# State-space chunks: the next chunk's front part moved ahead of the product block on TensorE

**Trace summary.** How to read it: one execution, slowest core, us unless ns; L and a number is a source line. 1 busy time by engine, 2 the same in 40 slices (tenths; PEclk the granted TensorE clock), 3 DMA queues, 4 the chain that set the end, 5 groups by cost and what they waited for, 6 DMA issues and landing times.

```text
span 2637.0 us, 49565 instructions
## 1 busy us (share of the span) xinstructions
PE 2564.6 (97%) x17637; PEld 2440.9 (93%) x17637; DVE 1604.4 (61%) x2589; ACT 954.3 (36%) x1797; POOL 334.0 (13%) x323
## 2 busy tenths in 40 slices
PE   7999999999999999999979999989999999999997
PEld 6888888888879999999979999989999999999997
DVE  4656765766675666566654451386556655776775
ACT  4443433433342545454452112342222222111333
POOL 0222222322231101010200002100000000000210
PEclk8999999999999999999979999999999999999999
DMA  6543443434433131313145434422222224222223
GB/s 138 96 111 77 101 103 82 108 85 106 84 77 62 37 97 35 100 34 87 49 160 193 166 118 133 138 81 71 75 75 75 75 75 166 95 100 76 76 62 113
DMA packets 341852, 249.72 MB, mean 95 GB/s; under 512 B 118868, under 2 KB 311208, under 8 KB 341672
## 3 DMA queue, kind: packets, MB, share of 16 engines
q1 hardware_dynamic: 341672, 247.37, 34.2%
HBM read 182.21 MB, written 65.10 MB: 94 GB/s over the span
## 4 chain that ended last, share of the span: by engine, by line
PE 87%; issue 5%; DVE 3%; ACT 2%; DMA 1%; POOL 0%; SPq 0%; DVEq 0%; POOLq 0%; ACTq 0%
PE banks L2417 18%; PE acc L709 16%; PE sacc L165 15%; PE bank L2806 10%; PE bank L165 7%; PE bank L2929 3%; PE o L802 3%; PE tp L788 3%; PE z L758 3%; PE tp L744 1%; PE bank L1922 1%; PE ys L1378 1%; PE ys L1383 1%; PE ys L1395 1%; PE o L813 1%
## 5 line engine op out<-in xcount | busy, mean ns | idle before, releaser
L1174 POOL TENSOR_TENSOR wgt<-wgt,left 128x128 f32<-128x128 f32 (+2 forms) x224 | 210.2, 944 | 579.3 <-DVE left L1121 411.2
L709 PE MATMUL acc<-operand_hi,w_hi 128*128 128x384 f32 x784 | 278.1, 355 | 0.8 <-PEq L227 0.8
L1121 DVE TENSOR_TENSOR_SCAN left<-keep,left 128x128 f32<-128x128 f32 (+2 forms) x224 | 241.6, 1091 | 43.4 <-ACT keep L957 41.1
L165 PE MATMUL sacc<-operand_hi,w_hi 128*128 128x384 f32 x768 | 267.1, 348 | 0.0
L709 PE MATMUL acc<-operand_hi,w_lo 128*128 128x384 f32 x784 | 264.2, 337 | 0.0
L709 PE MATMUL acc<-operand_lo,w_hi 128*128 128x384 f32 x784 | 263.5, 336 | 0.0
L165 PE MATMUL sacc<-operand_hi,w_lo 128*128 128x384 f32 x768 | 259.3, 338 | 0.0
L165 PE MATMUL sacc<-operand_lo,w_hi 128*128 128x384 f32 x768 | 259.3, 338 | 0.0
L139 ACT ACTIVATE w_hi<-w_raw 128x1024 fp32r<-128x1024 f32 x120 | 126.6, 1055 | 308.0 <-PE bank L2806 199.4
L148 DVE TENSOR_TENSOR w_lo<-w_raw,w_hi 128x1024 fp32r<-128x1024 f32 x120 | 148.8, 1240 | 119.7 <-ACT w_hi L139 118.7
L957 ACT ACTIVATE keep<-z 128x128 f32<-128x128 f32 (+2 forms) x224 | 108.9, 486 | 248.7 <-PE z L764 113.7
(11 more groups left out here) (406 smaller groups left out, 6410.9 us busy)
## 6 DMA issues: line engine op xcount, KB each, us to landing
w_raw<-in_w_in SPq DMA_DIRECT2D x65, 512.0 KB, 6.9
k_cache<-in_cache_k SPq DMA_DIRECT2D x256, 64.0 KB, 2.5
v_cache<-in_cache_v SPq DMA_DIRECT2D x64, 256.0 KB, 4.4
d_hid<-s_hidden SPq DMA_DIRECT2D x11, 1152.0 KB, 5.3
w_raw<-in_w_down SPq DMA_DIRECT2D x22, 512.0 KB, 3.6
w_raw<-in_w_gate SPq DMA_DIRECT2D x11, 512.0 KB, 4.1
w_raw<-in_w_up SPq DMA_DIRECT2D x11, 512.0 KB, 5.2
u_raw<-in_w_gate SPq DMA_DIRECT2D x11, 512.0 KB, 4.1
```

What stands on the lines that cost most here:

```text
L165: last = pe.matmul(acc[:, 0:RBN], w[:, k, :], a[:, k, rows], start=(n == 0), stop=(n == 3 * kts - 1 and more is None))
L709: last = pe.matmul(a[:, 0:RBN], w[:, k, :], x[:, k, rows], start=(k == 0 and n == 0), stop=(k == KT - 1 and n == 2))
L1121: dve.tensor_tensor_scan(rev(lf, c0, c1), rev(k, 0, n), rev(k, 0, n), lf[:, c1:c1 + 1], ALU.mult, ALU.bypass).then_inc(S.p_done, 1)
L1174: pool.tensor_tensor(w[:, 0:n], w[:, 0:n], left[left_of(u)][:, c0 + 1:c1 + 1], ALU.mult)\
```

**Old kernel.**

- time, median of 3 runs: 2630.98 us (2627.73 to 2636.42)
- the profiled execution's own time: 2638.77 us
- its span: 2637.0 us
- TensorE busy (matmul / weight load): 97% / 93%
- VectorE, ScalarE, GpSimd busy: 61%, 36%, 13%
- mean granted TensorE clock: 0.982
- the chain that ended last, on TensorE: 87%
- the scan's chunks lie in: 872 to 1344 us of the span

**Task.**

```python
acum = jnp.cumsum(dt * a_head, axis=2)
decay = jnp.exp(jnp.where(causal, seg, -jnp.inf))        # seg = acum_l - acum_s
cb = jnp.einsum('bclgn,bcsgn->bclsg', cm, bm)
y_diag = jnp.einsum('bclsg,bclsgr,bcsgr,bcsgrp->bclgrp', cb, decay, dt, x)
states = jnp.einsum('bclgn,bclgr,bclgrp->bcgrpn', bm, decay_end * dt, x)
def step(h, inp):
    s_c, d_c = inp
    return d_c[..., None, None] * h + s_c, h
h_last, h_in = lax.scan(step, h0, (states, chunk_decay))
y_off = jnp.einsum('bclgn,bcgrpn,bclgr->bclgrp', cm, h_in, jnp.exp(acum))
```

**Change tried.** In the loop over the chunks, the front part of chunk c+1 is issued on TensorE ahead of product block 15 + c; before, it was issued behind it. The order of the h0 transposes and of the back part of chunk c, behind the product block, is as before. Nothing else is changed: the same instructions, buffers and waits.

```diff
                 begin_front(i, 0)
                 for c in range(RT):
+                    if c < PT:
+                        begin_front(i, c + 1)
                     product(i, 15 + c)
                     if c < PT:
-                        begin_front(i, c + 1)
                         turn_h0(i, c)
                     back(i, c)
```

**Outcome.** New time over old: 1.0321, so slower.

The changed kernel takes 2719.03 us (median; 2715.92 to 2720.02), the kernel before 2632.84 us: a ratio of 1.0321, 95% interval 1.0309 to 1.0333. That is 86 us slower.

The account below looks back on a forecast made before the run. The prediction took TensorE to bound the state-space chunks. About 2631 us, plus 57 us of waits for ScalarE's exponentials and some 2 us of hand-over, gave 2690 us, range 2673 to 2706.

Parts of the forecast that it names:

- The forecast of the waits: TensorE's stalls for ScalarE's exponentials before the moved front parts: 14.3 us per group, 57 us over four groups.
- plain chunk: Chunks 1, 2 and 4: TensorE reaches the wait 2.21 us after a product block, exponentials end at 3.12; stall 0.91 us.
- weight split: Chunks 3 and 6: a weight split on ScalarE adds about 0.95 us, making the stall some 1.8 us.
- table load: Chunks 5 and 7: a table load of 1.28 us on ScalarE makes the stall about 2.2 us.
- ahead of chunk 1: Chunk 0's exponentials: nothing stands between, so TensorE waits from 1009.98 to 1013.60, a stall of 3.6 us.
- hand-overs: Passing from ScalarE back to TensorE at the 32 waits: some 2 us more in all.
- Nothing to gain: State-space chunks: TensorE runs without a gap at 7.03 us a chunk, so the change can save almost nothing.
- The step that failed: The sum over the moved chunks: 57 us of stalls and some 2 us of hand-over taken as the whole loss.
- the way in which the loss could vanish: Pauses return all of TensorE's missing clock, 47 us, and about 10 us of weight-load gaps vanish: about 2631 us.

**Why the prediction was right in direction and too small.**

**The main cause: TensorE now waits for ScalarE's exponentials.** The prediction said so too. The front part of a chunk overwrites the single bank of decay rows, so it must wait until ScalarE has made the exponentials of the chunk before. ScalarE makes those only after copying out the product block that TensorE has just finished. In the old order the next product block, 4.2 us long, hid both. The change took it away and left 2.2 us of work between a product block's end and the wait. The trace after shows 32 waits of 60.1 us in sum, out of 77 us by which the two profiled spans differ (86 us in the medians). With ScalarE's exponentials put ahead of its copy, 28 of the 32 waits vanished (14.7 us left) and the kernel was 29 us over the kernel before instead of 84 to 86. With the front part issued inside the product block, 1.04 us of matmuls later, the waits fell to 27.9 us and the time to 36 us over.

**The forecast of the waits held.** The prediction added up how long TensorE would wait in each chunk. It said 0.91 us in a plain chunk, 1.8 with a weight split, 2.2 with a table load and 3.6 ahead of chunk 1, 57 us in all and 2 for hand-overs. Measured: 0.93 to 1.02, 1.88, 2.36 and 3.7, 60.1 us in all. A table load on ScalarE takes 1.28 us in this trace, and a pause that holds one is 1.3 to 1.4 us longer than a plain one. The Trainium skill (ScalarE: Activation LUTs, What ACT_TABLE_LOAD costs) gives about 1.28 us for the load and about 2.66 us for a switch of tables with its drain. The trace agrees with the first figure; of the drain nothing shows in these pauses.

**Nothing to gain, as forecast.** TensorE had no gap in these chunks before (busy for all of the 100 us from 1009 to 1109), so an earlier front part filled nothing. With 28 of the 32 waits removed (14.7 us left) the kernel was still 29 us slower than before, and in a run with only three plain chunks of each group moved 8 us slower; none of the runs came below the kernel before.

**The step that failed: a pause was priced at its own length.** The sum took the 59 us of pauses as the whole cost: 2631 + 59 = 2690 us. Two things follow a pause and stood in the sum at nothing, without a reason.

- The clock. Behind 11 of the 12 pauses of 2.36 and 3.7 us, and one of the eight of 1.88, part of the next product block ran at half clock: as a rule some 5.74 us instead of 4.20, granted clock 0.70 to 0.72; about 16 us in sum. At the end of a group some clock came back, as is said below. Over the whole execution the granted clock fell from 0.982 to 0.978; time at half clock is 2 x (1 - clock) x span, 95 us before and 119 us after, and half of the 24 us more is lost: an estimate of 12 us. The Trainium skill (TensorE: Matmul & The Clock Gate, Terms) has the same rule: the penalty is the throttled time times one minus the clock ratio. The busy times agree with it: TensorE's rose by 17.4 us for the same instructions, which 12 by the clock and 6 by the next item make up. The test was to fill all pauses with repeated transposes, with order and release times as they were. No block behind a pause was slow any more (4.18 us), the granted clock was 0.985 instead of 0.979, the scan's decay rows ran from first to last in 519.7 us instead of 538.7, and the kernel was 12.5 us faster than the changed kernel on the same chip. So the clock is shown to take part; that 12.5 lies so near to 12 is in part luck, as the filled kernel also lost less clock at the ends of the groups.
- The restart. The four decay-row transposes take 0.62 us behind a wait and 0.44 without: 0.18 x 32, about 6 us. This is read from the traces; no run took it out by itself.

60 + 12 + 6 is 78 us, and the two profiled spans differ by 77. The medians differ by 84 to 86 us. The likely reason is the clock once more, as it differs between executions of one kernel: where the kernel before, the changed one and the one with filled pauses were run side by side, the medians of the granted clock were 0.985 before and 0.978 after the change. By these the clock costs some 20 us instead of 12, an estimate, and the sum is then 86 where 84 was measured. No run varied this by itself.

**The clock was thought of on the wrong side.** The prediction named the clock as the way in which the loss could vanish: pauses would give TensorE its missing clock back. Part of what was missing in the kernel before lay elsewhere in the scan: at the end of a group TensorE ran part of the time at half clock though it had not paused, and this did shrink after the change. Twenty us at the end of group 2, before and after, TensorE busy throughout in both:

```profile
1066.00:1086.00 20.00, 20.00 (x125) 19.02 (x123) 10.51 (x23) 6.91 (x11) 0.00 (x0) 0.83 0.13 34
1106.00:1126.00 20.00, 20.00 (x134) 19.02 (x133) 10.17 (x22) 7.54 (x13) 0.00 (x0) 0.91 0.12 34
```

The ends of groups 1 and 3 went from 0.83 to 0.91 and from 0.83 to 1.00, so the three together gave back about 7 us, an estimate from the missing share of the clock ((0.17 + 0.17 + 0.17 - 0.09 - 0.09) x 20 us). Behind the pauses about 16 us were lost. That leaves 9 us, against the 12 from the mean clock, in which 0.001 is already 2.7 us. So the thought had hold of something real, but the pauses cost more clock than came back.

The range reached to 2706 us; with the 18 us of these two terms the sum would have been 2631 + 59 + 18 = 2708 us, and the rest to 2719 is the difference between the profiled executions and the medians, as above, and 2 us in the median of the kernel before.

**What to carry to other kernels.**

Before moving a piece of work ahead of a long block, list what it waits for and what the long block was hiding; then follow the engine that must release it, with everything that stands before the release in that engine's own order (here a copy, a weight split, a table load). Where the limiting engine is TensorE, look at the matmuls behind a new pause too: in this kernel a pause of 2.36 us or more cost its length plus, nearly always, up to 1.6 us of half clock behind it, and each stop some 0.2 us. To gain from such a move, the releasing engine's order must be changed with it, and the limiting engine must have idle time to fill; here it had none, and the kernel with both orders changed was still 29 us slower.

**What the runs showed of the hardware.**

- Which pause the clock drops behind is not fixed by its length. In the run with only three plain chunks of each group moved, pauses of 0.56 and 0.93 us drew no drop (granted clock 1.00 over 100 us of group 2). Behind pauses of 1.88 us one block of eight was slow in the changed kernel, and three of eight with the longest pauses filled; one of these took 5.74 us at a clock of 0.70.
- The clock also falls without a pause: at the end of groups 1 to 3 of the kernel before, TensorE was busy in all of 20 us and was granted 0.83.
- Useless matmuls in a pause can pay: 492 more transposes, some 54 us of TensorE time in places where it waited anyway, made the kernel 12.5 us faster and the scan 19 us shorter.
